# Own attention keys as a split tile, sample keys in column tiles

## The chip, the cores and the metric

The kernel runs on the 8 cores of one Trainium2 chip. Each core computes the layer for its own 128 prompt frames and for 4 of the 32 sample frames; nothing is exchanged between cores. The metric is device time in microseconds of the slowest core. A core has TensorE (matmuls), VectorE, ScalarE, GpSimd and SyncE, each with its own instruction queue; they signal one another by semaphores.

## The reference

One layer of a hybrid streaming encoder, in float32. Cut to what matters here:

```python
h = rms_norm(x, g_mix)
rq, rk, rv, rg, dq, dk, dv, ga, gb = split(h @ w_in)
rq, rk = rope(rq), rope(rk) * RET_DK ** -0.5        # retention, 4 heads x 128
dq = rope(rms_norm(dq, g_qn))                       # attention, 4 heads x 2 maps x 128
dk = rope(rms_norm(dk, g_kn))
o_d = softmax(dq @ dk.T)[map 0] - lam * softmax(dq @ dk.T)[map 1]   # times dv
```

Prompt frames attend to all earlier prompt frames, so each core needs the attention keys of all prompt blocks. Sample frames attend to 128 cached keys and to the 32 sample keys. The keys after norm and rotation are outputs, too. Branches, ConvFFN and per-layer embeddings follow.

## The kernel before

The inputs of a core are 9 token tiles: seven blocks of other prompt frames (past tiles 0 to 6), its own 128 frames (`OWN`), and a tile `ET` of 34 rows: 32 sample frames and 2 frames just ahead of its own. `E` is 34 and `QW` 162, own and extra together. `P` is 128, `KT` the 8 pieces of the 1024 input features.

Six projections come first (`GROUPS`): rk, rq, dk0, dq0, dk1, dq1, 512 columns each, in three pairs of keys and queries. `group_steps(pair)` writes the order of a pair down by hand as a list of steps; TensorE, ScalarE, VectorE and GpSimd each run a loop over this list (`STEPS`) and emit their part of each step, so it sets the order of all four queues. A step is of one of two kinds:

- `("blocks", f)`: a projection of own and extra tokens with full float32 matmuls, features on the partitions: 32 matmuls of 128x128 weights by 162 tokens (136 where the group is queries and 26 samples of other cores are left out). ScalarE copies the result to `fm` (`features_out`).
- `("item", f, tile)`: one token tile in rows. For past tiles it is a *split* product (`project`): 24 matmuls of 512 columns with the tokens as the stationary operand, of high and low parts: `xs_hi` times `w_hi`, `xs_hi` times `w_lo`, `xs_lo` times `w_hi`. For `OWN` and `ET` it is four transposes that turn the features in `fm` into rows (`rows_of`).

After an item ScalarE squares and takes a root (attention groups) or scales (retention groups), VectorE normalises and rotates the rows into `turned` (or `dkp`, `rk_own`, `rk_e`), three items later TensorE turns the rows back (`turn`), and ScalarE copies them to `k_t` or `q_t`. Kept keys go to memory from GpSimd's queue (`keep`).

Weights: `w_hi` is made by ScalarE (`key_high`, 8 pieces), `w_lo` by VectorE (`key_low`, 8 pieces). There is one `w_hi`, so that of the next key group can be begun only when the last past item of the pair before has read it; `w_lo` of dk1 is written over its raw weights. Token halves: `xs_hi` by ScalarE (`tile_high`), `xs_lo` by GpSimd (`tile_low`), in a ring of three.

For the norm of x, the sums of squares of tiles 3 to 6 are taken by TensorE after their rk item (`token_squares`), one tile at a time in four batches with the first; ScalarE takes the root (`token_roots`), VectorE the scale (`token_scales`), which ScalarE's scaling of a retention item waits for. A batch may overwrite the bank only after the root of the one before.

The raw weights come in quarters (`quarter`) on SyncE's queue, when what they overwrite is used up (`used_up`).

Of the kernel before, what the change touches and what calls it, by code (L numbers as in the profile page):

```python
# [87 lines left out]
def group_steps(pair):  # L88
# [21 lines left out]
PAST_ITEMS = [n for n, (_, t) in enumerate(ITEMS) if t < OWN]  # L110
HALF = KT // 2
WARM_UP = 12
HALVES = 2 * len(PAST_ITEMS)
# [5 lines left out]
EARLY = 3  # L119
SQ_RING = 4  # L120
# [9 lines left out]
def halves_until(n):  # L130
    i = PAST_ITEMS.index(n)
    return 2 * i + (5 if n in ITEMS_OF[0] else 4)
# [28 lines left out]
EW = 2 * P + E  # L161
# [3 lines left out]
for _n, _w in (("g_mix", 8), ("g_ffn", 8), ("g_ple", 8), ("g_dn", 2), ("lam", 4), ("dec_past", NB * HEADS), ("gq", P), ("gk", P),  # L165
               ("cos", TILES * 64), ("sin", TILES * 64), ("ident", P), ("conv_w", 3 * 2 * FT), ("conv_b", 2 * FT),
# [21 lines left out]
def kernel_program(nc, t):  # L188
    with ExitStack() as ctx:
# [58 lines left out]
        a_e = sb("a_e", [P, HEADS, 8])  # L248
        a_c = sb("a_c", [P, HEADS, 8])
# [9 lines left out]
        least = sb("least", [2, 4, 32])  # L259
        sb("e_tail", [P, 2 * (KEYS - P) - 4 * EW - 8 * NB - P])  # L260
# [26 lines left out]
        st = sb("st", [P, 128])  # L287
        inv_b = sb("inv_b", [P, 2, QW])
        ones = sb("ones", [P, P])
# [29 lines left out]
        cos = c("cos").rearrange("p (t n) -> p t n", t=TILES)  # L319
        sin = c("sin").rearrange("p (t n) -> p t n", t=TILES)  # L320
# [44 lines left out]

        def used_up(before):

            if before in (1, 3):
                return [(S["fm_done"], 2 * before), (S["wl_done"], KT * (before + 1) // 2)]
            if before <= len(GROUPS):  # L370
                group = before - 1
                return [(S["fm_done"], 2 * before) if group % 2 else (S["proj"], ITEMS_OF[group][-1] + 1)]
            return [(S["unit_done"], before - len(GROUPS))]
# [22 lines left out]
        def _(sp):  # L396
# [43 lines left out]
            for j, n in enumerate(PAST_OF[2][0:6]):  # L440
# [3 lines left out]
                if j >= 2:  # L444
                    sp.wait_ge(S["half_done"], PAST_ITEMS.index(n) + 2)
                    quarter("dq1", j - 2)
            for used in used_up(6):
                sp.wait_ge(*used)
            for j, n in enumerate(PAST_OF[4]):
                sp.wait_ge(S["proj"], n + 1)  # L450
                sp.dma_start(x_rows[:, j, :], t["x_rows"][:, j, :]).then_inc(xr_in[j // 4], 16)
                if j < 4:
                    sp.wait_ge(S["half_done"], PAST_ITEMS.index(n) + 2)
                    quarter("rv0", j)
# [23 lines left out]
        def _(pool):  # L478
# [4 lines left out]
            def tile_low(j):  # L483

                if j >= HALVES:
                    return
                hi, lo = x_ring[j % X_RING]
                half, tile = j % 2, ITEMS[PAST_ITEMS[j // 2]][1]
                pool.wait_ge(S["xsh_done"], j + 1)
                pool.tensor_tensor(lo[:, :, :], xt[:, tile, half * HALF:(half + 1) * HALF, :], hi[:, :, :].bitcast(F32),  # L490
                                   ALU.subtract).then_inc(S["xsl_done"], 1)

            def keep(n):

                if n in KEPT:
                    g, tile = ITEMS[n]
                    pool.wait_ge(S["rope_done"], n + 1)
                    dst = t["o_k"][0:E] if tile == ET else t["o_k"][E:QW]
                    pool.dma_start(dst[:, (g // 2 - 1) * 512:g // 2 * 512], turned[0:rows(tile), RING[n] % 3, :]
                                   ).then_inc(k_st[KEPT.index(n)], 16)  # L500
# [14 lines left out]
            def rope_table(which, tile):  # L515
# [3 lines left out]
                pool.tensor_tensor(both[0], both[2], bc(cos[:, tile, :], 2), ALU.mult)  # L519
                pool.tensor_tensor(both[1], both[3], bc(sin[:, tile, :], 2), ALU.mult).then_inc(S["tables_done"], 1)  # L520

            tables, lows = list(rope), 2 * EARLY
            for kind, n in STEPS:
                if kind == "item":
                    if n in PAST_ITEMS[EARLY - 1:]:
# [64 lines left out]
        def _(pe):  # L590
# [44 lines left out]
            def blocks(f, name):  # L635
# [4 lines left out]
                for m in range(4):  # L640
                    if name in BY_BLOCK:
                        pe.wait_ge(block_in[name][m], 16)
                    if f and m % 2 == 0:
                        pe.wait_ge(S["fm_ev"], 2 * f - 1 + m // 2)
# [8 lines left out]
            def rows_of(f, tile, bank):  # L653

                r = rows(tile)
                pe.wait_ge(S["fm_ev"], 2 * f + 2)
# [6 lines left out]
            def project(n):  # L663
# [6 lines left out]
                if tile >= OWN:  # L670
# [3 lines left out]
                for half in range(2):  # L674
                    j = 2 * PAST_ITEMS.index(n) + half
# [11 lines left out]
            def turn(n):  # L687
# [12 lines left out]
            for kind, n in STEPS:  # L700
# [8 lines left out]
                else:  # L709
                    project(n)  # L710
                    if n in PAST_OF[0][EARLY:]:
                        token_squares(ITEMS[n][1] - EARLY + 1)
# [6 lines left out]
            for n, (f, j) in enumerate(U_ORDER):  # L719
# [5 lines left out]
                if j == 0 and 1 <= f <= 2:  # L725
                    pe.wait_ge(S["fm_ev"], 2 * len(GROUPS) + f)
# [34 lines left out]
            pe.wait_ge(S["fm_ev"], 2 * len(GROUPS) + 4)  # L761
# [43 lines left out]
            def scores(n):  # L805
# [10 lines left out]
                mm(ps[:, 3 - n % 2, 2 * P:EW], q_t[:, n, WINDOW:WINDOW + P], k_t[:, n, 0:E], True, True)  # L816
# [21 lines left out]
            def turn_e(h):  # L838
# [6 lines left out]
                pe.transpose(ps[0:E, 5 + n % 2, 2 * P:3 * P], e_e[:, 2 * h % 4, 2 * P:EW], ident).then_inc(S["at_done"], 1)  # L845
# [175 lines left out]
        def _(act):  # L1021
# [9 lines left out]
            def features_out(f):  # L1031
# [3 lines left out]
                for half in range(2):  # L1035
                    act.wait_ge(S["fm_done"], 2 * f + half + 1)
# [15 lines left out]
            def scaled(n):  # L1052
# [6 lines left out]
                if n in PAST_OF[0][EARLY:]:  # L1059
                    act.wait_ge(S["inv_done"], tile - EARLY + 2)  # L1060
                src = ps[0:r, n % 3, :]
                token_scale = inv[:, tile:tile + 1] if tile < OWN else 1.0
                if n in NORMED:
                    j = NORMED.index(n)
                    if j >= 2:
                        act.wait_ge(S["zn_done"], j - 1)
                    for m in range(4):
# [15 lines left out]
            def root(n):  # L1083
# [5 lines left out]
                act.wait_ge(S["sq_done"], j + 1)  # L1089
                act.activation(st[0:r, b:b + 4], st[0:r, b:b + 4], ACT.Sqrt, bias=eps[0:r, :], scale=1.0 / DK).then_inc(S["rt_done"], 1)  # L1090

            def turned_out(n):
# [7 lines left out]
                act.wait_ge(S["tr_done"], j + 1)  # L1100
# [849 lines left out]
```

## Time and profile before

| | us |
|---|---|
| median of 3 runs | 636.48 |
| their range | 636.07 to 637.79 |
| the profiled execution, device time | 635.87 |
| its span, slowest core | 634.1 |
| spans of the 8 cores | 633.1 to 634.1 |
| TensorE busy | 628.0 |
| VectorE busy | 327.4 |
| ScalarE busy | 227.7 |
| GpSimd busy | 104.1 |

The span runs from the first to the last instruction of the core; the device time of the same execution is 1.8 us more. All times below are from the span's start. A float32 matmul of the program shows as two records in the profile, one of the split product as one; recorded ends of matmuls overlap the next start, so pieces of TensorE are measured from start to start.

### The profile page before, as it was taken

The page shows a single profiled execution, that of the slowest core. Times are in us where ns is not written, and L with a number is a line of the kernel's source. Part 1 is how long each engine was busy: PE and PEld are TensorE (multiplying, and loading weights), DVE is VectorE, ACT ScalarE, POOL GpSimd, SP SyncE. Part 2 cuts the span into 40 slices and gives each one's busy share as a digit, 9 for nine tenths or more (in the row PEclk, how much of TensorE's full clock was granted, in tenths as well). Part 3 has the DMA queues.
Part 4 walks back from the last instruction along what each step waited for, and adds up shares of the span by engine and source line. Part 5 has one row for each costly group of instructions (what it writes and reads, how often), then busy time and mean ns, then how long its engine had stood idle before and what let it go on. Part 6 is the DMA issues. An engine that isn't in the chain of part 4 may idle for free.

```text
span 634.1 us, 11148 instructions; the slowest of 8 cores (633.1 to 634.1 us)
## 1 busy us (share of the span) xinstructions
PE 628.0 (99%) x4486; PEld 580.2 (92%) x4486; DVE 327.4 (52%) x710; ACT 227.7 (36%) x612; POOL 104.1 (16%) x155
## 2 busy tenths in 40 slices
PE   8999999999999999999999999999999999999997
PEld 8888988899889888997888999999999999999997
DVE  4878768975898221057777712113322556653103
ACT  2663446565665431033435436201001333331012
POOL 0567303613460000120000000000001000000000
PEclk9999999999999999999999999999999999999999
DMA  8747204510646204844555420034899999989994
GB/s 231 205 157 195 71 0 107 145 38 10 173 138 172 73 1 93 272 133 137 196 175 161 131 67 1 1 113 167 237 286 281 276 284 287 283 244 259 281 299 147
DMA packets 19731, 103.50 MB, mean 163 GB/s; under 512 B 2274, under 2 KB 2946, under 8 KB 12512
## 3 DMA queue, kind: packets, MB, share of 16 engines
q1 hardware_dynamic: 18144, 96.39, 52.5%
q0 software_dynamic: 1536, 6.40, 2.9%
q8 instruction: 36, 0.59, 0.4%
q14 instruction: 15, 0.12, 0.1%
HBM read 99.87 MB, written 2.92 MB: 162 GB/s over the span
## 4 chain that ended last, share of the span: by engine, by line
PE 86%; ACT 1%; DVE 1%; issue 1%; ACTq 0%; DVEq 0%
PE ps L592 82%; PE ps L697 2%; PE ps L659 1%; PE ps L835 1%; ACT w_hi L1138 0%; PE ps L844 0%; ACT z L1078 0%; ACT a_t L1255 0%; DVE a_low L1581 0%; ACT xs_hi L1154 0%; ACT rk_t L1101 0%; DVE xr L1773 0%; PE ps L857 0%; DVE e_e L1623 0%; DVE gates L1772 0%
## 5 line engine op out<-in xcount | busy, mean ns | idle before, releaser
L592 PE MATMUL ps<-ho,wbuf 128*128 128x136 f32 (+1 forms) x1024 | 130.7, 286 | 0.5 <-ACT fm L1037 0.5
L592 PEld LDWEIGHTS ps<-ho,wbuf 128*128 128x128 f32 x1024 | 127.1, 189 | 3.0 <-issue 2.9
L592 PE MATMUL ps<-xn,wbuf 128*128 128x136 f32 x832 | 97.2, 279 | 0.0
L592 PEld LDWEIGHTS ps<-xn,wbuf 128*128 128x128 f32 x832 | 96.7, 190 | 0.1
L490 POOL TENSOR_TENSOR xs_lo<-xt,xs_hi 128x512 fp32r<-128x512 f32 x42 | 65.2, 1564 | 107.5 <-ACT xs_hi L1154 107.5
L592 PE MATMUL ps<-w_hi,xs_hi 128*128 128x512 f32 x168 | 68.0, 405 | 0.0
L592 PE MATMUL ps<-w_hi,xs_lo 128*128 128x512 f32 x168 | 66.0, 393 | 0.0
L592 PE MATMUL ps<-w_lo_dk,xs_hi 128*128 128x512 f32 x112 | 44.2, 395 | 0.0
L592 PE MATMUL ps<-hid,wbuf 128*128 128x136 f32 x352 | 40.9, 279 | 0.0
L592 PEld LDWEIGHTS ps<-hid,wbuf 128*128 128x128 f32 x352 | 40.8, 190 | 0.0
L592 PEld LDWEIGHTS ps<-w_hi,xs_lo 128*128 128x128 f32 x168 | 31.5, 188 | 7.5
L592 PE MATMUL ps<-a_t,x_hi 128*128 128x272 f32 (+1 forms) x128 | 38.2, 298 | 0.0
L592 PEld LDWEIGHTS ps<-w_hi,xs_hi 128*128 128x128 f32 x168 | 31.6, 188 | 6.8
L592 PE MATMUL ps<-a_t,x_lo 128*128 128x272 f32 (+1 forms) x128 | 36.7, 287 | 0.0
L592 PE MATMUL ps<-a_low,x_hi 128*128 128x272 f32 (+1 forms) x128 | 36.7, 287 | 0.0
L1361 ACT ACTIVATE cv<-u,cst 128x134 f32<-128x134 f32 x44 | 19.5, 491 | 46.2 <-DVE u L1730 46.2
L1069 ACT ACTIVATE sq_z<-ps,st 128x128 f32<-128x128 f32 x56 | 19.8, 366 | 28.9 <-PE ps L592 28.9
L1154 ACT ACTIVATE xs_hi<-xt 128x512 fp32r<-128x512 f32 x42 | 25.4, 630 | 13.1 <-PE ps L592 13.1
L1738 DVE SCALAR_TENSOR_TENSOR cv<-u,cst,cv 128x134 f32<-128x134 f32 x88 | 27.3, 350 | 0.8
L1726 DVE TENSOR_TENSOR u<-ps,inv_b 128x272 f32<-128x272 f32 x22 | 9.7, 441 | 30.9 <-PE ps L592 30.8
L1630 DVE TENSOR_TENSOR x_lo<-x_rows,x_hi 128x1024 fp32r<-128x1024 f32 x8 | 9.8, 1221 | 30.0 <-ACT x_hi L1276 30.0
L592 PEld LDWEIGHTS ps<-w_lo_dk,xs_hi 128*128 128x128 f32 x112 | 21.1, 188 | 4.2
(267 smaller groups left out, 1068.8 us busy)
## 6 DMA issues: line engine op xcount, KB each, us to landing
wbuf<-in_w SPq DMA_DIRECT2D x54, 1024.0 KB, 6.8
wbuf<-in_w SPq DMA_DIRECT2D x32, 512.0 KB, 6.0
wbuf<-in_w SPq DMA_DIRECT2D x16, 704.0 KB, 6.1
xt<-in_x_past SPq DMA_DIRECT2D x7, 512.0 KB, 9.5
x_rows<-in_x_rows SPq DMA_DIRECT2D x7, 512.0 KB, 4.6
cst<-in_cst POOLq DMA_DIRECT2D x1, 1703.5 KB, 9.9
x_rows<-in_x_rows SPq DMA_DIRECT2D x1, 1024.0 KB, 9.3
cst<-in_cst SPq DMA_DIRECT2D x1, 768.0 KB, 7.0
```

The lines of the kernel that those rows point to most:

```text
L490: pool.tensor_tensor(lo[:, :, :], xt[:, tile, half * HALF:(half + 1) * HALF, :], hi[:, :, :].bitcast(F32), ALU.subtract).then_inc(S["xsl_d ...
L592: return pe.matmul(out, lhs, rhs, start=start, stop=stop)
L659: last = pe.transpose(ps[0:r, bank, m * P:(m + 1) * P], fm[:, f % 2, m, tile_cols(tile)], ident)
L697: last = pe.transpose(ps[:, 3 + j % 2, m * P:m * P + r], src[0:r, m * P:(m + 1) * P], ident[0:r, 0:r])
L835: last = pe.transpose(ps[:, 5 + n % 2, j * P:(j + 1) * P], e_own[:, map_slot(h, 0), at_key:at_key + P], ident)
L1069: last = act.activation(sq_z[0:r, cut], src[:, cut], ACT.Square, scale=token_scale, accum_out=st[0:r, 64 + 4 * (j % 2) + m:65 + 4 * (j % 2 ...
L1154: act.activation(x_ring[j % X_RING][0][:, :, :], xt[:, tile, half * HALF:(half + 1) * HALF, :], ACT.Copy).then_inc(S["xsh_done"], 1)
L1361: act.activation(cv[:, g % 3, half, 2:Q], u[:, g % 3, half, 2:Q], ACT.Identity, bias=col("conv_b", j), scale=col("conv_w", 4 * FT + j)).th ...
L1630: dve.tensor_tensor(x_lo[f % 2][:, :, :], x_rows[:, 0:KT, f * P:(f + 1) * P], x_hi[f % 2][:, :, :].bitcast(F32), ALU.subtract).then_inc(S[ ...
L1726: dve.tensor_tensor(u[:, g % 3, :, :], pair_bank(5 + g % 3), bc(inv_b[:, 0, 0:Q], 2), ALU.mult).then_inc(S["u_cp"], 1)
L1738: last = dve.scalar_tensor_tensor(v, u[:, g % 3, half, tap:Q - 2 + tap], col("conv_w", tap * 2 * FT + 2 * g + half), v, ALU.mult, ALU.add)
```

## The change

The own tile of the attention keys (dk0, dk1) is projected like a past tile: a split item of 24 matmuls, placed after past tile 2, with its halves taken from `xo`. The sample keys are projected by 32 full float32 matmuls with the 32 sample tokens as the stationary operand: one matmul for each k and each of the four maps, and the map m writes to partitions 32m to 32m + 31, so the tile has the four maps on the partitions and 128 columns (`strips`). Its squares, norm, rotation and turn are done on one map's width instead of four, with a table of the sample positions repeated four times; the two halo frames' keys, which nothing reads, fall away. So `blocks` of dk0 and dk1 are gone; a new step `weights` stands for the making of the high and low parts alone. In the second pair the order is now query blocks, held query rows of the pair before, strips; in the third it is strips, query blocks, held rows. The token squares of tiles 5 and 6 become one batch behind the `ET` item of rk. Waits follow the new order; the output of the sample keys has a tensor of its own.

```diff
-    held = [("item", q - 2, ET)] if pair else []
-    order = [("blocks", k)] + held + [("blocks", q), past[0], keys[0], past[1], past[2], keys[1]]
+    held = [("item", q - 2, ET), keys[1]]
+    first = [("blocks", q)] + held if pair < 2 else [held[1], ("blocks", q), held[0]]
+    order = [("weights", k)] + first + [past[0], past[1], past[2], keys[0]]
...
-PAST_ITEMS = [n for n, (_, t) in enumerate(ITEMS) if t < OWN]
+def strips(g, t):
+    return g in (2, 4) and t == ET
+
+SPLIT_ITEMS = [n for n, (g, t) in enumerate(ITEMS) if t < OWN or (g in (2, 4) and t == OWN)]
+BLOCK_ORDER = [0] + [n for kind, n in STEPS if kind == "blocks" and n] + [len(GROUPS) + 1]
...
+TILE_BATCHES = [(0, EARLY), (EARLY, EARLY + 1), (EARLY + 1, EARLY + 2), (EARLY + 2, NB)]
+BATCH_AT = {PAST_OF[0][EARLY]: 1, PAST_OF[0][EARLY + 1]: 2, ITEMS.index((0, ET)): 3}
...
+        def x_half(tile, half):
+            part = slice(half * HALF, (half + 1) * HALF)
+            return xo[:, part, E:QW] if tile == OWN else xt[:, tile, part, :]
...
-            for j in range(4):
-                sp.wait_ge(S["proj"], LAST_RET - 2 + j)
-                quarter("dq0", j)
+            for j, n in enumerate((ITEMS_OF[0][4], PAST_OF[0][4])):
+                sp.wait_ge(S["proj"], n + 1)
+                quarter("dq0", 2 * j)
+                sp.wait_ge(S["half_done"], 5 + j)
+                quarter("dq0", 2 * j + 1)
...
             def token_squares(batch):
-                pe.wait_ge(S["sqt_done"], EARLY + 1 + batch)
+                first, end = TILE_BATCHES[batch]
+                pe.wait_ge(S["sqt_done"], end + 1)
                 if batch:
                     pe.wait_ge(S["rt_tok"], batch)
-                for tile in (EARLY - 1 + batch,) if batch else (*range(EARLY), OWN, ET):
+                for tile in range(first, end) if batch else (*range(EARLY), OWN, ET):
...
-                if tile >= OWN:
+                if strips(g, tile):
+                    w = blocks_of(GROUPS[g])
+                    landed(GROUPS[g])
+                    for k in range(KT):
+                        for m in range(4):
+                            last = mm(ps[32 * m:32 * (m + 1), n % 3, 0:P], ho[:, k, 0:NS], w[:, k, m, :], k == 0, k == KT - 1)
+                    last.then_inc(S["proj"], 1)
+                    return
+                if n not in SPLIT_ITEMS:
                     rows_of(g, tile, n % 3).then_inc(S["proj"], 1)
...
+                if strips(g, tile):
+                    pe.transpose(ps[:, 3 + j % 2, 0:P], src[:, 0:P], ident).then_inc(S["tr_done"], 1)
+                    return
...
-                if kind == "blocks":
-                    if n in (2, 4):
-                        key_high(n, range(HALF))
+                if kind == "weights":
+                    key_high(n, range(HALF))
+                elif kind == "blocks":
+                    if n in (3, 5):
+                        key_high(n - 1, range(HALF, KT))
...
-                if g:
-                    dve.wait_ge(S["fm_done"], 2 * g + 2)
+                if g == 4:
+                    dve.wait_ge(S["proj"], ITEMS_OF[g][0] + 1)
...
-                if kind == "blocks":
-                    if n in (3, 5):
-                        key_low(n - 1)
+                if kind == "weights":
+                    key_low(n)
+                if kind != "item":
                     continue
...
-            dve.memset(a_e[:, :, :], 0.0)
```

TensorE's queue between the first and the second pair, before; `ho` are the normed own and extra tokens, `wbuf` raw weights, `fm` features, `rk_e` the sample rows of rk. After the last token squares come the row transposes of the own rq tile:

```order
L592 MATMUL ps<-ones,sq_t 128x1
L659 MATMUL ps<-cst,fm 128x128 x4
L697 MATMUL ps<-cst,rk_e 128x34 x4
L592 MATMUL ps<-ho,wbuf 128x162 x32
L659 MATMUL ps<-cst,fm 34x128 x4
L592 MATMUL ps<-ho,wbuf 128x136 x32
L592 MATMUL ps<-w_hi,xs_hi_112 128x512
```

The same place of the changed kernel:

```order
L680 MATMUL ps<-cst,fm 128x128 x4
L729 MATMUL ps<-cst,rk_e 128x34 x4
L612 MATMUL ps<-ho,wbuf 128x136 x32
L680 MATMUL ps<-cst,fm 34x128 x4
L612 MATMUL ps<-wbuf,ho 32x128 x32
L612 MATMUL ps<-w_hi,xs_hi_113 128x512
```

The 32 matmuls of 162 columns are gone, the query blocks stand in their place, and 32 strips of 32 partitions by 128 columns stand ahead of the first past item.

TensorE's queue between the second and the third pair, before; the first row is a turn of an earlier item, the second the rows of the own dq0 tile:

```order
L697 MATMUL ps<-cst,turned 128x128 x4
L659 MATMUL ps<-cst,fm 128x128 x4
L697 MATMUL ps<-cst,turned 128x128 x4
L592 MATMUL ps<-ho,wbuf 128x162 x32
L659 MATMUL ps<-cst,fm 34x128 x4
L697 MATMUL ps<-cst,turned 128x128 x4
L592 MATMUL ps<-ho,wbuf 128x136 x32
L592 MATMUL ps<-w_hi,xs_hi_110 128x512
```

The same place of the changed kernel:

```order
L729 MATMUL ps<-cst,turned 128x128 x4
L680 MATMUL ps<-cst,fm 128x128 x4
L729 MATMUL ps<-cst,turned 128x128 x4
L612 MATMUL ps<-wbuf,ho 32x128 x32
L729 MATMUL ps<-cst,turned 128x128 x4
L612 MATMUL ps<-ho,wbuf 128x136 x32
L680 MATMUL ps<-cst,fm 34x128 x4
L729 MATMUL ps<-cst,turned 128x128 x4
L612 MATMUL ps<-w_hi,xs_hi_109 128x512
```

The strips have taken the place of the key blocks, and the held rows have moved behind the query blocks.

VectorE's queue at the start of the second pair, before: the rotation of the own rq tile (five rows), that of the sample rq rows, then the low parts of the weights:

```order
L1502 TENSOR_TENSOR rot<-z,cst 128x4x64
L1503 TENSOR_TENSOR rot<-z,cst 128x4x64
L1504 TENSOR_TENSOR turned<-z,cst 128x512
L1507 TENSOR_TENSOR turned<-turned,rot 128x4x64
L1508 TENSOR_TENSOR turned<-turned,rot 128x4x64
L1502 TENSOR_TENSOR rot<-z,cst 34x4x64
L1503 TENSOR_TENSOR rot<-z,cst 34x4x64
L1504 TENSOR_TENSOR turned<-z,cst 34x512
L1507 TENSOR_TENSOR turned<-turned,rot 34x4x64
L1508 TENSOR_TENSOR turned<-turned,rot 34x4x64
L1420 SCALAR_TENSOR_TENSOR w_lo_dk_91<-wbuf,cst,w_hi 128x512 x8
```

The same place of the changed kernel, from the last two rows of the own tile's rotation on:

```order
L1549 TENSOR_TENSOR turned<-turned,rot 128x4x64
L1550 TENSOR_TENSOR turned<-turned,rot 128x4x64
L1461 SCALAR_TENSOR_TENSOR w_lo_dk_91<-wbuf,cst,w_hi 128x512 x8
L1544 TENSOR_TENSOR rot<-z,cst 34x4x64
L1545 TENSOR_TENSOR rot<-z,cst 34x4x64
L1546 TENSOR_TENSOR turned<-z,cst 34x512
```

The low parts now stand ahead of the sample rows' rotation.

## Rows read from the trace of the kernel before

**Rows 1.** The page: TensorE, granted clock and transfers in 40 slices.

```profile
PE 628.0 (99%) x4486; PEld 580.2 (92%) x4486; DVE 327.4 (52%) x710; ACT 227.7 (36%) x612; POOL 104.1 (16%) x155
...
PEclk9999999999999999999999999999999999999999
DMA  8747204510646204844555420034899999989994
```

**Rows 2.** Timeline of TensorE, second group: start us, us, instruction, count, [idle before].

```profile
71.37 9.10 PE L592 MATMUL ps<-ho,wbuf 128*128 128x162 f32 x64
80.31 0.60 PE L659 MATMUL ps<-cst,fm 128*34 128x128 f32 x4
81.45 7.65 PE L592 MATMUL ps<-ho,wbuf 128*128 128x136 f32 x64 [0.54 <-ACT fm L1037]
88.85 0.48 PE L592 MATMUL ps<-w_hi,xs_hi 128*128 128x512 f32 x1
```

**Rows 3.** The chain in order of time: start us, us, what.

```profile
78.54 1.99 ACT w_hi L1138 x4
```

**Rows 4.** The same chain in the second group, transposes and split items.

```profile
94.67 0.44 PE ps L659 x4
...
95.55 5.60 PE ps L592 x24
101.14 0.36 PE ps L697 x4
...
126.54 5.75 PE ps L592 x24
```

**Rows 5.** Timeline of TensorE, third group.

```profile
132.14 0.60 PE L697 MATMUL ps<-cst,turned 128*128 128x128 f32 x4
...
133.45 8.99 PE L592 MATMUL ps<-ho,wbuf 128*128 128x162 f32 x64
142.28 0.60 PE L659 MATMUL ps<-cst,fm 128*34 128x128 f32 x4
...
150.48 0.49 PE L592 MATMUL ps<-w_hi,xs_hi 128*128 128x512 f32 x1
```

**Rows 6.** TensorE by line and shape: count, busy us, mean ns, idle before.

```profile
L592 PE MATMUL ps<-wbuf,u_t 128*128 128x256 f32 x64 | 14.1, 379 | 0.0
...
L592 PE MATMUL ps<-k_t,q_t 128*32 128x256 f32 x64 | 5.1, 391 | 0.0
```

**Rows 7.** Timeline of TensorE, sample rows of rk.

```profile
58.17 0.60 PE L659 MATMUL ps<-cst,fm 128*34 128x128 f32 x4
58.52 0.48 PE L592 MATMUL ps<-w_hi,xs_hi 128*128 128x512 f32 x1
```

**Rows 8.** Timeline of ScalarE, root of tile 4.

```profile
58.83 0.24 ACT L1109 ACTIVATE st<-ps,eps 128x1 f32<-128x1 f32 x1
```

**Rows 9.** Timeline of VectorE, scales, first steps of rotations, low parts.

```profile
70.20 0.15 DVE L1438 RECIPROCAL st<-st 128x1 f32<-128x1 f32 x1
...
72.00 0.42 DVE L1502 TENSOR_TENSOR rot<-z,cst 128x256 f32<-128x256 f32 x1 [1.26 <-ACT z L1078]
...
76.11 0.15 DVE L1438 RECIPROCAL st<-st 128x1 f32<-128x1 f32 x1
...
77.91 0.42 DVE L1502 TENSOR_TENSOR rot<-z,cst 128x256 f32<-128x256 f32 x1 [1.26 <-ACT z L1078]
...
79.98 0.42 DVE L1502 TENSOR_TENSOR rot<-z,cst 128x256 f32<-128x256 f32 x1
...
86.65 5.38 DVE L1420 SCALAR_TENSOR_TENSOR w_lo_dk<-wbuf,cst,w_hi 128x512 fp32r<-128x512 f32 x8
```

**Rows 10.** Timeline of ScalarE, high parts of the third group.

```profile
136.40 2.56 ACT L1138 ACTIVATE w_hi<-wbuf,cst 128x512 fp32r<-128x512 f32 x4
```

**Rows 11.** Timeline of VectorE, last step of the query rotation.

```profile
139.60 0.69 DVE L1499 TENSOR_TENSOR turned<-turned,rot 128x512 f32<-128x512 f32 x1
```

**Rows 12.** Transfers from 100 to 145 us: issues, KB each, median us to landing.

```profile
wbuf<-in_w SPq DMA_DIRECT2D x7, 512.0 KB, 4.3
```

More of the change, by code:

```diff
@@ L119, with batch_of @@
 EARLY = 3
+TILE_BATCHES = [(0, EARLY), (EARLY, EARLY + 1), (EARLY + 1, EARLY + 2), (EARLY + 2, NB)]
+BATCH_AT = {PAST_OF[0][EARLY]: 1, PAST_OF[0][EARLY + 1]: 2, ITEMS.index((0, ET)): 3}
+def batch_of(tile):
+    return next(j for j, (first, end) in enumerate(TILE_BATCHES) if first <= tile < end)
 SQ_RING = 4
@@ L158 @@
 PG_BANKS = (0, 1, 2, 4)
-EW = 2 * P + E
+EW = 2 * P + NS
 WINDOW = Q0 - 24
@@ L287, in kernel_program @@
         st = sb("st", [P, 128])
+        least_at = here()
         inv_b = sb("inv_b", [P, 2, QW])
+        least = at("least", [2, 4, 32], least_at)
         ones = sb("ones", [P, P])
@@ L1066, in scaled @@
                         act.wait_ge(S["zn_done"], j - 1)
+                    if strips(g, tile):
+                        act.activation(sq_z[:, 0:P], ps[:, n % 3, 0:P], ACT.Square,
+                                       accum_out=st[:, 64 + 4 * (j % 2):65 + 4 * (j % 2)]).then_inc(S["sq_done"], 1)
+                        return
                     for m in range(4):
@@ L1089, in root @@
                 act.wait_ge(S["sq_done"], j + 1)
+                if strips(*ITEMS[n]):
+                    act.activation(st[:, b:b + 1], st[:, b:b + 1], ACT.Sqrt, bias=eps[:, :], scale=1.0 / DK).then_inc(S["rt_done"], 1)
+                    return
                 act.activation(st[0:r, b:b + 4], st[0:r, b:b + 4], ACT.Sqrt, bias=eps[0:r, :], scale=1.0 / DK).then_inc(S["rt_done"], 1)
@@ L1100, in turned_out @@
                 act.wait_ge(S["tr_done"], j + 1)
+                if strips(g, tile):
+                    act.activation(dst[:, m0:m0 + 4, 0:NS], ps[:, 3 + j % 2, 0:P].rearrange("p (m n) -> p m n", m=4),
+                                   ACT.Copy).then_inc(S["tr_ev"], 1)
+                    return
                 act.activation(dst[:, m0:m0 + 4, cols], ps[:, 3 + j % 2, :].rearrange("p (m n) -> p m n", m=4)[:, :, 0:r],
@@ L1107, in token_roots @@
                 if batch:
-                    tile = EARLY - 1 + batch
-                    act.activation(st[:, tile:tile + 1], ps[:, 7, tile:tile + 1], ACT.Sqrt, bias=eps[:, :], scale=1.0 / D
+                    first, end = TILE_BATCHES[batch]
+                    act.activation(st[:, first:end], ps[:, 7, first:end], ACT.Sqrt, bias=eps[:, :], scale=1.0 / D
                                    ).then_inc(S["rt_tok"], 1)
@@ L1143, in tile_high @@
                     return
-                n, half = PAST_ITEMS[j // 2], j % 2
+                n, half = SPLIT_ITEMS[j // 2], j % 2
                 tile = ITEMS[n][1]
-                act.wait_ge(xt_in[tile], 16)
+                act.wait_ge(S["x_own_in"] if tile == OWN else xt_in[tile], 16)
                 if j >= X_RING:
@@ L1150, in tile_high @@
                     if before_half:
-                        act.wait_ge(S["proj"], PAST_ITEMS[before] + 1)
+                        act.wait_ge(S["proj"], SPLIT_ITEMS[before] + 1)
                     else:
                         act.wait_ge(S["half_done"], before + 1)
-                act.activation(x_ring[j % X_RING][0][:, :, :], xt[:, tile, half * HALF:(half + 1) * HALF, :],
-                               ACT.Copy).then_inc(S["xsh_done"], 1)
+                act.activation(x_ring[j % X_RING][0][:, :, :], x_half(tile, half), ACT.Copy).then_inc(S["xsh_done"], 1)
             key_high(0, range(HALF))
@@ L1433, in token_scales @@
                 dve.wait_ge(S["rt_tok"], batch + 1)
-                tiles = slice(EARLY - 1 + batch, EARLY + batch) if batch else slice(0, EARLY)
+                tiles = slice(*TILE_BATCHES[batch])
                 if not batch:
@@ L1451, in _ @@
             for kind, n in STEPS[1:]:
-                if kind == "blocks":
-                    if n in (3, 5):
-                        key_low(n - 1)
+                if kind == "weights":
+                    key_low(n)
+                if kind != "item":
                     continue
-                if n in PAST_OF[0][EARLY:]:
-                    token_scales(ITEMS[n][1] - EARLY + 1)
+                if n in BATCH_AT:
+                    token_scales(BATCH_AT[n])
                 g, tile = ITEMS[n]
-                r = rows(tile)
-                src = z[0:r, n % 2, :]
+                r, M = (P, 1) if strips(g, tile) else (rows(tile), 4)
+                W = M * DK
+                src = z[0:r, n % 2, 0:W]
                 if n in NORMED:
@@ L1631, in x_low @@
                                   ALU.subtract).then_inc(S["xl_done"], 1)
+            dve.memset(a_e[:, :, :], 0.0)
             for h in range(HEADS):
@@ L1794, in shape_tables @@
     pos[0:E, ET] = np.concatenate([PAST + run, np.maximum(halo, 0)])
+    pos[:, TILES] = np.tile(PAST + run, 4)
     freq = np.float32(10000.0) ** (-np.arange(0, DK, 2, dtype=np.float32) / np.float32(DK))
@@ L1927 @@
     t = {n[3:]: nc.dram_tensor(n, list(v.shape), F32, kind="ExternalInput").ap() for n, v in maps[0].items()}
-    for n, shape in (("o_y", [P, KT, Q]), ("o_k", [QW, MAPS * DK]), ("o_v", [P, KT, Q]),
+    for n, shape in (("o_y", [P, KT, Q]), ("o_k", [P, MAPS * DK]), ("o_ke", [2, P, DK]), ("o_v", [P, KT, Q]),
                      ("o_state", [P, 2, HEADS, DV]), ("o_conv", [P, 2 * FT, 4])):
```

108 lines of the change are left out of this document (54 added, 54 removed).

## The prediction

> **What bounds the kernel now.** I read the page first, then TensorE's timeline where the change works, then the chain of waits and the lists of ScalarE and VectorE beside it. The page leaves no doubt: TensorE is busy 628.0 us, 99% of the span, and the granted clock is full in all 40 slices [rows 1]. So a change is worth what it takes off TensorE's queue, less the waits that it opens. The second group (dk0, dq0) shows the one wait in this stretch: the blocks of dk0 run from 71.37 to 80.31, the held query rows follow, and the blocks of dq0 start only at 81.45, after ScalarE has copied the features out [rows 2]. ScalarE was late because four high parts of the weights, 1.99 us of the chain, stand ahead of that copy in its queue [rows 3]. From 88.85 on TensorE goes from one piece to the next.
>
> I count TensorE's pieces from start to start, since matmuls overlap. In the second group a split item of 24 matmuls takes 5.60 to 5.75 us (mean of the six full ones in the chain 5.64), four transposes of 128 columns 0.44, four of 34 columns 0.36 [rows 4].
>
> **What the change takes off TensorE.** Second group: the key blocks, 80.31 - 71.37 = 8.94 us; the wait between held rows and query blocks, 81.45 - 80.31 - 0.44 = 0.70, since what follows the blocks of dq0 is now held rows and strips that need no copy of theirs; the row transposes of the own tile and of the sample tile, 0.44 each; the turn of the sample keys, 0.36. Together 10.88. Third group: key blocks 142.28 - 133.45 = 8.83 [rows 5], the same transposes 1.24; together 10.07.
>
> **What it adds.** In each group one more split item, 5.64; one turn of a full tile in place of four small ones, a quarter of 0.44, 0.11; and the strips.
>
> The strips are 32 matmuls, each of two records as all full float32 matmuls here, with a stationary operand of 32 columns and 128 moving columns. That shape is not in the trace, but its kin is: the scores of the sample queries, 128x32 by 256 columns. The eight records of one map cover 5.1 / 8 = 0.64 us, although 64 records last 391 ns each; a record of 256 columns on the whole array takes 14.1 / 64 = 0.22 us, so one after another they would take 1.76 [rows 6]. 0.64 is two rounds of four side by side (0.44) and a fill and tail of 0.20. With 128 columns a record is 0.11 (also 0.44 / 4 for the transposes [rows 4]): 64 records are 7.04 in a row, 1.76 four abreast, with one fill and tail 1.96. I take 2.0. The bounds are 1.76 (tail hidden) and 7.04 (no overlap once weights change with every k); if each of the eight k drained by itself it would be 8 x (0.22 + 0.20) = 3.4. I choose the low end because in the scores, too, the second round has other weights than the first and still no gap.
>
> The Trainium skill gives a measured factor for such tiles (TensorE: Matmul & The Clock Gate, Why this matters for your kernels): four row tiles ran 3.07 times as fast as one after another, and column tiles stay close to row tiles. By that the strips would take 7.04 / 3.07 = 2.3 us, and the gain would be 0.6 us smaller in all; the trace's own 1.76 / 0.64 = 2.75 with its tail agrees roughly.
>
> So each group adds 5.64 + 0.11 + 2.0 = 7.75: the second gains 10.88 - 7.75 = 3.13, the third 10.07 - 7.75 = 2.32.
>
> **The new batch of token squares.** The squares of tiles 5 and 6 now come together behind the sample rows of rk. They must wait until ScalarE has taken the root of tile 4 out of the same bank. TensorE is through with those rows 58.52 - 58.17 = 0.35 us after 58.17 [rows 7]; the root ends at 58.83 + 0.24 = 59.07 [rows 8]; with 0.1 for the signal, TensorE stands 0.65. The four small records only move. Everything on TensorE lies behind this stop, so I charge all 0.65. It is no more if ScalarE's order holds, and nothing if the root came half a microsecond earlier: 0 to 1.
>
> **What the hiding rests on.** The key blocks used to cover the making of the weights' high and low parts. The new first past item of the second group is reached at 71.37 + 0.65 + 7.40 (query blocks, 81.45 to 88.85) + 0.44 + 2.0 = 81.9. VectorE's low parts ended at 92.0 before (5.38 from 86.65). They now stand ahead of the held rows' rotation, and the token scales that made VectorE wait twice for ScalarE (70.20 to 72.00 and 76.11 to 77.91) become one earlier step of 0.54 [rows 9]. From 70.20: scale 0.54, a rotation slowed beside GpSimd 4.11 (72.00 to 76.11), two free ones of 2.07 (77.91 to 79.98): the lows begin at 79.0, the first is there at 79.7, and later ones follow every 0.67 while TensorE uses one in 0.70. Spare: 2.2 us. Without the new batch this spare time would be gone: the lows would begin where the query rotation ended, 79.98 + 2.07 = 82.05.
>
> Third group, from the end of the last past item at 132.14: rows and turns 1.31, strips 2.0, turn 0.44, query blocks 150.48 - 142.28 - 0.88 = 7.32, rows and turn 0.88: past items at +12.0 instead of +18.3 [rows 5]. ScalarE begins the high parts at 136.40, +4.3 [rows 10]; VectorE is free of the query rotation at 140.29, +8.2 [rows 11], and the strips have released the raw weights by then; first low part +8.9. Spare: 3 us. The query weights dq1: the last quarter is asked for at half of the last past item, 2.8 before its end, and needed 3.75 after it; a quarter lands in 4.3 [rows 12]. Hidden with 2 us to spare. ScalarE, VectorE and GpSimd get one split tile more per group and lose the own tile's rows; a split item leaves them 6 us of TensorE time, and VectorE's step for one is its rotation above. The constants grow by one tile of cosines and sines, read long after that load; the moved memset is one small step of VectorE; the scores of 32 keys for 34 are two columns narrower: together under 0.3 us even if nothing hid them.
>
> **Sum.** 3.13 + 2.32 - 0.65 = 4.8 us. The profiled execution took 635.87, so the sum gives 631.1. The median of the runs shown, 636.48, lies 0.6 above that execution; I put the forecast between, at 631.4.
>
> **Rivals.**
> A. The strips don't overlap. Each item takes 7.04, the change adds 10.1 us to the sum: 635.87 - 4.8 + 10.1 = 641.2, slower. For it: no shape here changes its column tiles' weights eight times under one accumulation. Against: 0.64 for eight records of the kin. From 4.4 us per item on, the change loses.
> B. The strips drain at every k: 3.4 each, 2.8 us more in all, 633.9, which is about the limit of what can be told. For it: the fill and tail of 0.20 do stand around every group of eight in the scores. Against: between the two rounds of a group there is none. The Trainium skill says that a change of tiling mode drains the array (TensorEngine Tiling, Key Properties); within the item the mode stays, so by that rule only entry and exit pay.
> C. VectorE is late for the second group. If GpSimd slows the two free rotations as it did the third (4.11 for 2.07), the lows come 4.1 later and TensorE stands 1.9: 633.0. For it: VectorE's list shows that stretching elsewhere; against: GpSimd has only two subtractions there.
> D. The gain is given back later, because a stage after the groups is paced by its weights from memory: up to all of it, 635.9. For it: the transfers of the last third of the span are nearly always busy [rows 1]. Against: TensorE is as busy there, and it releases the slots that the weights land in, so the stream moves forward with it.
>
> **How the numbers follow.** The forecast, by itself 629.8 to 632.6 (strips 1.76 to 2.4 each, the stop 0 to 1, and the 0.6 between execution and median): 0.70. B or C: 0.16. D: 0.06. A: 0.08. A measurement of this kernel tells about 0.3%, 1.9 us, from nothing. Faster: the forecast and two thirds of B and C, 0.81; within: the rest of these and D, 0.11; slower: A, 0.08. The range 629.8 to 635.0 takes in B, C and part of D and leaves out A.
>
> **What would show it.** In the profile after: no records of 128x162 with dk weights and no wait of TensorE for the features at the second group; 64 records of 128x32 by 128 columns twice, each set covering about 2 us; 48 more records of 128x512; a wait of about 0.6 us on ScalarE's root near 58.6; past items starting 7 us (second) and about 9 us (third, with what went before) earlier than 88.85 and 150.48, of which the added split item takes 5.6 back. Strips of 7 us, or a wait of TensorE for the low parts, would make the forecast wrong.

## The result and the profile after

| | before | after |
|---|---|---|
| median, us | 636.28 (4 runs, 635.81 to 637.79) | 631.65 (4 runs, 631.39 to 631.92) |
| ratio, 95% interval | | 0.9923 [0.9906, 0.9941] |
| the profiled execution: device time, span | 635.87, 634.1 | 631.92, 630.1 |
| spans of the 8 cores | 633.1 to 634.1 | 628.1 to 630.1 |

The changed kernel is faster by 0.8%, 4.9 us by the ratio, and lies 0.25 us above the forecast of 631.4. Its page, TensorE, granted clock and transfers in 40 slices, to be held against [rows 1]:

```profile
PE 622.0 (99%) x4512; PEld 572.1 (91%) x4512; DVE 335.0 (53%) x709; ACT 228.2 (36%) x599; POOL 106.9 (17%) x159
...
PEclk9999999999999999999999999999999999999999
DMA  8646113313355004634454210034788888878894
```

TensorE is still busy 99% of the span and its clock still full; it has 6.0 us less to do, though it runs 26 records more. All that it waited for on that core (us in total, times, longest):

```profile
PE ps L612 <- DVE ho L1447: 1.8, 1, 1.8
PE ps L612 <- DVE ones L1428: 1.6, 1, 1.6
PE ps L612 <- ACT st L1152: 0.4, 1, 0.4
PE ps L612 <- DVE sq_own L1435: 0.3, 1, 0.3
PE ps L612 <- DVE pt_o L1601: 0.3, 1, 0.3
```

`ho`, `ones` and `sq_own` are the start; `pt_o` stands at 267 us, behind the groups, and the kernel before has the same wait of 0.3 there. In the part that was changed one wait is new, that for ScalarE's `st`, and the wait for the features is gone [rows 2]. There is none for a low part of the weights.

TensorE's timeline of the profiled core (core 2) from the sample rows of rk to the first past item of the second group (start us, us, instruction, count, idle before):

```profile
59.48 0.60 PE L680 MATMUL ps<-cst,fm 128*34 128x128 f32 x4
60.53 0.58 PE L612 MATMUL ps<-ones,sq_t 128*128 128x1 f32 x4 [0.45 <-ACT st L1152]
...
73.12 0.44 PE L729 MATMUL ps<-cst,rk_e 34*128 34x34 f32 x4
73.49 7.68 PE L612 MATMUL ps<-ho,wbuf 128*128 128x136 f32 x64
81.00 0.60 PE L680 MATMUL ps<-cst,fm 128*34 128x128 f32 x4
81.53 1.95 PE L612 MATMUL ps<-wbuf,ho 128*32 128x128 f32 x64
83.42 0.50 PE L612 MATMUL ps<-w_hi,xs_hi 128*128 128x512 f32 x1
```

The strips stand as 64 records in 1.95 us. The stop for the new batch: from the sample rows to the squares 60.53 - 59.48 = 1.05, where four transposes of 34 columns otherwise give way after 0.35 [rows 7], so 0.70. All eight cores show this wait, 0.4 us of it idle. ScalarE's root, which the squares wait for, ends at 60.38, and its high parts and VectorE's low parts follow (ScalarE, then VectorE):

```profile
60.14 0.24 ACT L1152 ACTIVATE st<-ps,eps 128x1 f32<-128x1 f32 x1
...
75.03 5.02 ACT L1181 ACTIVATE w_hi<-wbuf,cst 128x512 fp32r<-128x512 f32 x8
```

```profile
69.55 0.15 DVE L1479 RECIPROCAL st<-st 128x2 f32<-128x2 f32 x1
...
80.32 5.39 DVE L1461 SCALAR_TENSOR_TENSOR w_lo_dk<-wbuf,cst,w_hi 128x512 fp32r<-128x512 f32 x8
...
139.02 5.38 DVE L1461 SCALAR_TENSOR_TENSOR w_lo_dk<-wbuf,cst,w_hi 128x512 fp32r<-128x512 f32 x8
```

The low parts begin 3.10 us ahead of the first past item of the second group, at 80.32 against 83.42. Third group, TensorE, from the last past item of the second on, with the turn of the sample tile at 154.50:

```profile
130.94 0.60 PE L729 MATMUL ps<-cst,turned 128*128 128x128 f32 x4
...
131.82 0.60 PE L729 MATMUL ps<-cst,turned 128*128 128x128 f32 x4
132.35 1.96 PE L612 MATMUL ps<-wbuf,ho 128*32 128x128 f32 x64
134.23 0.66 PE L729 MATMUL ps<-cst,turned 128*128 128x128 f32 x4
134.73 7.58 PE L612 MATMUL ps<-ho,wbuf 128*128 128x136 f32 x64
...
142.94 0.48 PE L612 MATMUL ps<-w_hi,xs_hi 128*128 128x512 f32 x1
...
154.50 0.27 PE L726 MATMUL ps<-cst,turned 128*128 128x128 f32 x1
154.53 0.48 PE L612 MATMUL ps<-w_hi,xs_hi 128*128 128x512 f32 x1
```

The past items begin at 142.94 - 130.94 = 12.0 after the last past item, as the prediction had it.

**Where the time came from.** For the comparison I use the same core of both executions, core 2, and cut TensorE's time at the first key blocks of rk, at the first piece of the second group, at the first of the third, and at the blocks behind the groups. Before, core 2 stood at 11.51, 70.98, 132.49 and 195.81; after, at 13.28, 73.49, 132.35 and 192.81.

| core 2, us | before | after | change |
|---|---|---|---|
| first group | 59.47 | 60.21 | +0.74 |
| second group | 61.51 | 58.86 | -2.65 |
| third group | 63.32 | 60.46 | -2.86 |
| behind the groups | 437.26 | 437.24 | -0.02 |

One number differs between cores: before, the wait for the features was 0.70 on the slowest core [rows 2] and about as long on two others, but 0.13 to 0.23 on the other five, and 0.14 on core 2. There the blocks of dq0 start 0.58 after the held rows, of which 0.44 are the rows themselves:

```profile
79.92 0.60 PE L659 MATMUL ps<-cst,fm 128*34 128x128 f32 x4
80.50 0.35 PE L592 MATMUL ps<-ho,wbuf 128*128 128x136 f32 x1
```

So a core that stood the longer wait gained 3.2 in the second group: 133.45 - 71.37 = 62.08 before [rows 2, 5] against 58.86.

For the experiments I use one stretch that holds all three groups, from the first key blocks of rk to the first matmul of the stage behind (`dk_hi`), as a mean over the 8 cores. It leaves out the start, which shifts by itself: the first blocks began anywhere between 11.13 and 13.28 in this profile, as the first constants landed. The whole time carries that shift, since it is that of the slowest core. The stretch: 193.37 before, 188.24 after, 5.13 less.

### The profile page after: what moved, and what is told of

Same layout as the page of the kernel before. It is cut to its first block, busy times and chain, and to the rows that moved or that the text cites. A ratio compares the mean times of both kernels' runs of the same rounds, so it can differ in the third digit from the quotient of the medians.

```text
span 630.1 us, 11190 instructions; the slowest of 8 cores (628.1 to 630.1 us)
## 1 busy us (share of the span) xinstructions
PE 622.0 (99%) x4512; PEld 572.1 (91%) x4512; DVE 335.0 (53%) x709; ACT 228.2 (36%) x599; POOL 106.9 (17%) x159
## 4 chain that ended last, share of the span: by engine, by line
PE 95%; DVE 2%; DMA 2%; issue 0%; ACT 0%; DVEq 0%; ACTq 0%; POOLq 0%
PE ps L612 92%; PE ps L729 2%; DMA cst<-in_cst 2%; PE ps L680 1%; PE ps L867 1%; PE ps L876 0%; DVE sq_ring L1469 0%; ACT a_t L1297 0%; DVE a_low L1623 0%; DVE inv_b L1445 0%; ACT z L1114 0%; DVE rot L1544 0%; DVE dkp L1546 0%; DVE sq_ring L1468 0%; DVE xr L1816 0%
## 5 line engine op out<-in xcount | busy, mean ns | idle before, releaser
L612 PE MATMUL ps<-ho,wbuf 128*128 128x136 f32 (+1 forms) x896 | 112.8, 284 | 1.8 <-DVE ho L1447 1.8
L612 PEld LDWEIGHTS ps<-ho,wbuf 128*128 128x128 f32 x896 | 109.5, 189 | 4.2 <-issue 4.0
L508 POOL TENSOR_TENSOR xs_lo<-xt,xs_hi 128x512 fp32r<-128x512 f32 x42 | 62.7, 1507 | 95.5 <-ACT xs_hi L1197 95.5
L612 PE MATMUL ps<-w_hi,xs_hi 128*128 128x512 f32 x184 | 74.3, 404 | 0.0
L612 PE MATMUL ps<-w_hi,xs_lo 128*128 128x512 f32 x184 | 72.3, 393 | 0.0
L612 PE MATMUL ps<-w_lo_dk,xs_hi 128*128 128x512 f32 x128 | 50.4, 394 | 0.0
L612 PEld LDWEIGHTS ps<-w_hi,xs_lo 128*128 128x128 f32 x184 | 34.6, 188 | 8.0
L612 PEld LDWEIGHTS ps<-w_hi,xs_hi 128*128 128x128 f32 x184 | 34.6, 188 | 7.5 <-issue 0.2
L1105 ACT ACTIVATE sq_z<-ps,st 128x128 f32<-128x128 f32 x64 | 22.6, 365 | 34.1 <-PE ps L612 34.1
L612 PEld LDWEIGHTS ps<-w_lo_dk,xs_hi 128*128 128x128 f32 x128 | 24.1, 188 | 4.8
```

The costliest lines, as they stand in the source:

```text
L508: pool.tensor_tensor(lo[:, :, :], x_half(tile, half), hi[:, :, :].bitcast(F32), ALU.subtract).then_inc(S["xsl_done"], 1)
L612: return pe.matmul(out, lhs, rhs, start=start, stop=stop)
L1105: last = act.activation(sq_z[0:r, cut], src[:, cut], ACT.Square, scale=token_scale, accum_out=st[0:r, 64 + 4 * (j % 2) + m:65 + 4 * (j % 2 ...
```

## The experiments

Every kernel below was timed against the kernel before on the same chip, and its edit is against the changed kernel. The first four ran together (before: 636.61 median), the last two together (before: 636.31).

| run | median us | ratio, 95% interval | stretch, us |
|---|---|---|---|
| changed kernel again | 632.43 | 0.9931 [0.9919, 0.9943] | 188.30 |
| tiles 5 and 6 apart | 633.50 | 0.9948 [0.9935, 0.9960] | 189.38 |
| the batch one item later | 631.85 | 0.9925 [0.9911, 0.9939] | 187.55 |
| third group in the order of the second | 634.34 | 0.9964 [0.9951, 0.9977] | 190.89 |
| strips with the maps outside | 640.64 | 1.0070 [1.0054, 1.0086] | 196.30 |
| own tile in full float32 | 634.60 | 0.9976 [0.9966, 0.9986] | 191.15 |

**The changed kernel again**, no edit, as the level for the others.

> The changed kernel once more, as the measure for the three beside it. Both theories: about 631.6 us, TensorE stands about 0.45 us for ScalarE's root near the sample rows of rk, and the sets of strips take 1.9 to 2.0 us each.

632.43, and the stretch within 0.06 us of the first profile. So the stretch tells differences of some 0.1 us, where the two medians of this kernel lie 0.8 apart. It is one profiled execution a run, and a single core that waits elsewhere can lift its mean, as in two runs below.

**Tiles 5 and 6 apart**, a batch of squares for each tile, as before:

```diff
-TILE_BATCHES = [..., (EARLY + 2, NB)]
-BATCH_AT = {..., ITEMS.index((0, ET)): 3}
+TILE_BATCHES = [..., (EARLY + 2, EARLY + 3), (EARLY + 3, NB)]
+BATCH_AT = {..., PAST_OF[0][EARLY + 2]: 3, PAST_OF[0][EARLY + 3]: 4}
```

> The changed kernel, but the token squares of tiles 5 and 6 are taken one tile at a time behind their past items again. Theory (the batch pays for itself by starting VectorE's low parts early): the stop of TensorE at the sample rows of rk is gone (0.75 us less), but VectorE waits twice for ScalarE again, its low parts of dk0 begin about 3 us later, and TensorE stands at the first past item of the second group, 1 to 1.5 us, in the list of waits under the low parts; in all 0.3 to 0.8 us slower than the changed kernel. Rival (the batch is a pure loss, the cover was ample): no wait for the low parts, 0.75 us faster than the changed kernel.

The stretch grew by 1.08. The stop for `st` was gone, and on the profiled core TensorE stood for the first low part instead:

```profile
80.71 1.96 PE L612 MATMUL ps<-wbuf,ho 128*32 128x128 f32 x64
84.37 0.47 PE L612 MATMUL ps<-w_hi,xs_hi 128*128 128x512 f32 x1 [1.71 <-DVE w_lo_dk L1461]
```

VectorE had begun that part at 83.48. Behind each of two scales it had waited 1.26 us for ScalarE:

```profile
71.62 0.15 DVE L1479 RECIPROCAL st<-st 128x1 f32<-128x1 f32 x1
...
73.42 0.42 DVE L1544 TENSOR_TENSOR rot<-z,cst 128x256 f32<-128x256 f32 x1 [1.26 <-ACT z L1114]
...
77.53 0.15 DVE L1479 RECIPROCAL st<-st 128x1 f32<-128x1 f32 x1
...
79.34 0.42 DVE L1544 TENSOR_TENSOR rot<-z,cst 128x256 f32<-128x256 f32 x1 [1.26 <-ACT z L1114]
...
83.48 0.74 DVE L1461 SCALAR_TENSOR_TENSOR w_lo_dk<-wbuf,cst,w_hi 128x512 fp32r<-128x512 f32 x1
```

1.71 for the wait less 0.74 for the stop is 0.97. Seven cores lost 0.98 as a mean; core 0, with a stretch of 190.14, lifts the mean of all to 1.08. Both the wait and the cost are above what was expected, 1 to 1.5 and 0.3 to 0.8. The common batch is worth its stop, because it takes VectorE's waits away, not because it saves TensorE anything.

**The batch one item later**: it is still common, but comes after the past item of tile 5, when ScalarE's root is long done:

```diff
-BATCH_AT = {..., ITEMS.index((0, ET)): 3}
+BATCH_AT = {..., PAST_OF[0][EARLY + 2]: 3}
```

> The changed kernel, but the batch of token squares 5 and 6 stands one item later, behind past tile 5. Theory (the stop is only the batch standing too close behind the one before it): ScalarE has the root of tile 4 long since, no stop of TensorE there, 0.75 us less; VectorE still waits once instead of twice, its low parts begin about 1.3 us later than in the changed kernel and still in time; 630.9 us. Rival (the low parts have no spare time left): the stop reappears as a wait of TensorE for the low parts at the first past item of the second group, and the time stays at 631.6.

Neither wait is left: on the profiled core TensorE waited only at the start and, behind the groups, for `pt_o`.

```profile
PE ps L612 <- DVE sq_own L1435: 1.9, 1, 1.9
PE ps L612 <- DVE ones L1428: 1.6, 1, 1.6
PE ps L612 <- DVE pt_o L1601: 0.3, 1, 0.3
```

The stretch is 0.75 shorter, which is the first group's +0.74 given back. The cover shrinks with it: the low parts begin 0.99 ahead of the first past item (82.77 and 83.76) instead of 3.10. It has the lowest median of the runs that shared a chip, 0.58 below the changed kernel, but against the changed kernel the intervals of the whole time overlap: the stop is shown by the stretch and not by the median.

**Third group in the order of the second**, query blocks, held rows, strips:

```diff
-    first = [("blocks", q)] + held if pair < 2 else [held[1], ("blocks", q), held[0]]
+    first = [("blocks", q)] + held
```

> The changed kernel, but the third group has the order of the second: query blocks, held query rows, sample keys. Theory (the third group's own order is there because the low parts of dk1 are written over the raw weights that the strips read): VectorE can begin the low parts only when the strips are done, so TensorE stands 0.4 to 1.0 us for them at the first past item of the third group, and the kernel is that much slower than the changed one. Rival (the order does not matter): no wait there, the same time within 0.2 us.

It cost 2.6 us, more than twice the upper end expected. VectorE, then TensorE:

```profile
138.68 0.69 DVE L1541 TENSOR_TENSOR turned<-turned,rot 128x512 f32<-128x512 f32 x1
142.94 7.47 DVE L1461 SCALAR_TENSOR_TENSOR w_lo_dk<-wbuf,cst,w_hi 128x512 fp32r<-128x512 f32 x8 [3.56 <-PE ps L612]
```

```profile
140.91 1.96 PE L612 MATMUL ps<-wbuf,ho 128*32 128x128 f32 x64
142.80 0.66 PE L729 MATMUL ps<-cst,turned 128*128 128x128 f32 x4
143.84 0.47 PE L612 MATMUL ps<-w_hi,xs_hi 128*128 128x512 f32 x1 [0.38 <-DVE w_lo_dk L1461]
...
146.78 0.50 PE L612 MATMUL ps<-w_hi,xs_hi 128*128 128x512 f32 x1 [0.62 <-DVE w_lo_dk L1461]
...
150.47 0.50 PE L612 MATMUL ps<-w_hi,xs_hi 128*128 128x512 f32 x1 [0.57 <-DVE w_lo_dk L1461]
```

VectorE stands idle for 3.56 us with its rotation done, until the last strip: the low parts of dk1 are written over the raw weights that the strips read. They start at 142.94, when TensorE has but a turn left ahead of the past item, and take 7.47 instead of 5.38, with two subtractions of GpSimd beside them:

```profile
144.73 1.44 POOL L508 TENSOR_TENSOR xs_lo<-xt,xs_hi 128x512 fp32r<-128x512 f32 x1 [13.43 <-ACT xs_hi L1197]
148.56 1.30 POOL L508 TENSOR_TENSOR xs_lo<-xt,xs_hi 128x512 fp32r<-128x512 f32 x1 [2.38 <-ACT xs_hi L1197]
```

The slower pace is that of two low parts alone. The fourth starts 0.20 after a subtraction has begun and ends 0.56 after it is over; the eighth, 1.77 long from 148.63, does the same with the other, and the remaining six take 0.74 to 0.75 each:

```profile
144.93 1.80 DVE L1461 SCALAR_TENSOR_TENSOR w_lo_dk<-wbuf,cst,w_hi 128x512 fp32r<-128x512 f32 x1
```

All eight cores show it: the part that starts during a subtraction takes 1.77 to 1.80. In the changed kernel no low part of dk0 or dk1 has a subtraction beside it; on core 2 the third group's end at 144.40, ahead of the first one at 145.87. TensorE's second and third stop end just behind the two long parts (146.73 and 150.41); the first past item lasts 151.27 - 143.84 = 7.43 against 5.62 (from 142.94 to the turn at 148.56) in the changed kernel, 1.81 more, and the stop ahead of it costs 142.80 to 143.84, 1.04 where a turn ahead of blocks takes 0.50. Together 2.35 of the 2.6. The expected 0.4 to 1.0 had priced the late start, and not the slower pace behind it. No run took the subtractions away, so that they hold VectorE up is read from the timing alone.

**Strips with the maps outside**: the same matmuls, but a map's eight stand one behind another:

```diff
-                    for k in range(KT):
-                        for m in range(4):
+                    for m in range(4):
+                        for k in range(KT):
```

> The changed kernel with the two loops of the sample keys' strips exchanged: a map's eight accumulating matmuls are issued one after another, so that neighbouring records all write the same column tile, and only the map changes it. The arithmetic is the same. Theory: the strips overlap because neighbouring records lie in different column tiles. Then the 64 records of a set cover about 64 x 0.11 = 7.0 us instead of 1.95, on two sets, so TensorE's span grows by 10.1 us and the time is about 642 us, slower than the kernel before (ratio 1.008 to 1.010). Rival: a record in narrow tiles is cheap whatever its neighbours write; then a set stays at about 2 us and the time at 632. In between, at 3.4 us a set, lies an overlap at the borders of the maps alone.

Slower than the kernel before, by 0.7%. First by line and shape (count, busy us, mean ns, idle before), the changed kernel and then this one; then this one's timeline in the second group:

```profile
L612 PE MATMUL ps<-wbuf,ho 128*32 128x128 f32 x128 | 3.9, 274 | 0.0
```

```profile
L612 PE MATMUL ps<-wbuf,ho 128*32 128x128 f32 x128 | 11.9, 274 | 0.0
```

```profile
81.41 5.95 PE L612 MATMUL ps<-wbuf,ho 128*32 128x128 f32 x64
87.30 0.50 PE L612 MATMUL ps<-w_hi,xs_hi 128*128 128x512 f32 x1
```

The records are as many and as long, 274 ns each; only their neighbours differ. A set takes 5.89 from start to start instead of 1.89, 8.0 us for the two, and the stretch grew by 196.30 - 188.30 = 8.0. So the overlap belongs to neighbours in different column tiles, and the rival of cheap narrow records falls. (Neighbours in one column tile here also add to the same sums, which this run does not separate; but four transposes on the whole array, which don't, keep the same pace of 0.44 / 4 = 0.11 [rows 4].) Expected were 7.0 a set. The single records show why it is less: within a map they start 0.109 apart, but the maps start 1.34 apart and not 16 x 0.109 = 1.75, since the first record of the next map starts at 82.752, while three later starts still belong to the map before (82.855, 82.965, 83.074); the records don't name their map, this is read from their spacing. 3 x 1.34 + 1.75 and a tail of 0.2 make 5.97.

**Own tile in full float32**, eight matmuls of 512 columns right behind the strips, instead of the split item:

```diff
-SPLIT_ITEMS = [n for n, (g, t) in enumerate(ITEMS) if t < OWN or (g in (2, 4) and t == OWN)]
+SPLIT_ITEMS = [n for n, (g, t) in enumerate(ITEMS) if t < OWN]
...
+                if tile == OWN and g in (2, 4):
+                    w = w_of(GROUPS[g], 2 * SLOT).rearrange("p (k n) -> p k n", k=KT)
+                    for k in range(KT):
+                        last = mm(ps[:, n % 3, :], ho[:, k, E:QW], w[:, k, :], k == 0, k == KT - 1)
```

> The changed kernel with the own keys' tile as eight plain float32 matmuls of 512 columns on the unsplit features, right behind the strips, in place of the split item of 24; the past tiles, the strips and the orders of the rest stay. Theory: TensorE's queue sets the end, and a full float32 matmul of 512 columns is two records of about 0.43 us, so the tile takes 8 x 2 x 0.43 = 6.9 us against 5.64 for the split item: 2 x 1.25 = 2.5 us slower than the changed kernel, about 634.9 us. It stands ahead of the past items, so the low parts get 7 us more cover, and no wait for them appears. Rival: the split tile's side work (three subtractions and copies on ScalarE and GpSimd, one more tile of halves in each group) costs TensorE more than the 1.25 us saved; then this kernel is as fast as the changed one or faster, 632.4 or less.

634.60, as expected: about 2.9 above the changed kernel by the ratios (0.0045 x 636). On core 2, third group, the tile takes 142.78 - 135.91 = 6.87:

```profile
135.42 0.66 PE L735 MATMUL ps<-cst,turned 128*128 128x128 f32 x4
135.91 7.03 PE L612 MATMUL ps<-wbuf,ho 128*128 128x512 f32 x16
142.78 0.60 PE L735 MATMUL ps<-cst,turned 128*128 128x128 f32 x4
```

Seven cores have stretches of 190.79 to 191.00, 2.6 above the changed kernel; core 0 has 193.18, since it waited 2.5 us for token squares in the first group, and it lifts the mean. The 7 us of extra cover bought nothing, as there was no wait to cover.

## Why the prediction was right, and where it missed

**The strips: right.** 2.0 expected; 1.89 and 1.88 to the next start, and the transposes ahead of them take 0.53 (81.00 to 81.53, 131.82 to 132.35) where the same ones elsewhere take 0.44: 1.98 in all. Rivals A and B are gone: there is no gap at any k. The exchanged loops come near to what A would have cost, 5.89 for its 7.04. They also bear out its break-even: two sets of 5.89 make the stretch 196.30 - 193.37 = 2.93 longer than before, so each would have to be 1.47 shorter, 4.4, to come out even.

The Trainium skill says that a change of tiling mode drains the array (TensorEngine Tiling, Key Properties). The trace fits it and would give it a size: 0.09 ahead of the strips, 0.06 behind (the turn of 0.50 at 134.23 instead of 0.44), none inside. But transposes take the same 0.53 ahead of the turns of 34 rows (195.85 to 196.38 in the kernel before), so that the 0.09 is a drain is not shown. The Trainium skill also gives 3.07 for four row tiles and has column tiles close to row tiles (TensorE: Matmul & The Clock Gate, Measured speedup vs the span model). Here the gain is larger: 64 x 0.109 = 7.0 over 1.95 is 3.6, and the measurement decides.

**The stop at the batch: right.** 0.65 expected, 0.70 at the place and 0.74 for the first group; the run that moves the batch gives 0.75 back. TensorE starts 0.15 after the root ends (60.38 to 60.53), where 0.1 was assumed.

**The cover of the second group: right.** The low parts were to begin 2.9 ahead of the first past item (79.0 and 81.9) and begin 3.10 ahead. That without the common batch they would be late was shown by the run with tiles 5 and 6 apart. Rival C did not come: the two rotations behind the slowed one run free.

**The cover of the third group: right.** High parts at +4.3 (135.21 by ScalarE's list), low parts at 139.02 - 130.94 = +8.1 (expected +8.2), past items at +12.0. The clause "the strips have released the raw weights by then" carries more than its place in the text shows: with another order it is the wait that counts.

**The second group: the total right for the core it was read from, in part by luck.** 3.13 expected, 3.2 there, 2.65 on core 2. The 0.70 of the wait for the features was read from the slowest core, and 0.14 stands on core 2. What the change adds cost 7.45 and not 7.75: 5.54 for the split item (eight take 45.37, seven took 39.83), 0.03 for the turn, 1.88 for the strips. The 0.3 went elsewhere: the query blocks take 7.52 instead of 7.40, and two sets of transposes 0.53 instead of 0.44.

**The third group: a term was mis-sized.** 2.32 expected, 2.86 measured. The step "So each group adds 5.64 + 0.11 + 2.0 = 7.75" is 0.6 too high here. Seven split items took 39.81 before (5.69 each) and eight take 45.07 (5.63 each): the added one costs 5.26, because its neighbours became shorter, and the mean was not the price of one more. The added turn costs 0.03 (154.50 to 154.53) instead of 0.11. The strips, 1.88, save another 0.12; the rest takes 0.04 back.

**The sum: close, in part by luck.** 4.8 expected. The stretch lost 5.13 as a mean over the cores, and 5.4 on the cores with the long wait (193.67 to 188.2). The medians differ by 4.6. In the profiled executions the mean span of the eight cores fell by 4.46 alone: of the 5.13, 0.26 went at the start, where the first blocks began at 12.05 instead of 11.79 as a mean, and 0.41 behind the stretch. The slowest core shows 4.0, since it began its blocks at 13.28 after and at 11.91 before. How much of this lies in the runs without a profile can't be seen. So the groups gained more than the sum had, and places that the sum had at nothing took some of it away.

**Rival D: in part, on some cores.** Behind the groups core 2 takes 437.24 for 437.26. But from the first `dk_hi` to the end the eight cores take 428.88 as a mean for 428.47, and core 7 takes 429.77 for 428.52. There TensorE stands at 597 us for weights from memory, which no core did behind the stretch before (core 7, changed kernel):

```profile
PE ps L612 <- DMA wbuf<-in_w: 1.1, 1, 1.1
```

The second profile of the same kernel has no such wait, and 428.70 as a mean. So up to 1.1 us of the gain can be lost there on a core, but not in every execution.

## What to carry to other kernels

Where TensorE is busy all the time, count its queue from start to start, and give a narrow product its own column tiles only if the loop over the tiles is the inner one; the order of two loops was worth 8 us here, and decided between faster and slower. Work that falls away also takes cover away: list for each helper when it must be ready, what stands ahead of it in its queue, and which reader of a buffer it must outwait, since an order that looks free on TensorE can turn exactly there. For differences of about 1 us, compare the stretch of the change on all cores, and not the time of the slowest.

## What the runs showed of the hardware

- A record of one column tile can start ahead of records of another tile that the program issued before it: one starts ahead of three at each border of maps, as the spacing of the single records has it, and 0.4 us is gained at each.
- Four column tiles at 128 columns overlap almost fully though each matmul brings new weights: 64 records cover 1.89 us to the next start, in fours 0.109 apart, which is the time of one record alone.
- One more split item between others cost 5.54 in the second group and 5.26 in the third, where its kind takes 5.58 to 5.75, as the items around it were shorter by some hundredths each. Why was not tried.
- VectorE's eight low parts took 5.38 in one order and 7.47 in another; the difference stands in the two parts that started during a subtraction of GpSimd, 1.80 and 1.77 instead of 0.75. In the kernel before it was the other way round: there one subtraction beside the low parts of dk1 lasted 4.4, and the low parts kept 0.73 to 0.74.
